# Packed constants, modulation weights loaded first, and three value projections moved into the opening of a two-layer decoder trunk

**Profiler page.** One profiled execution on the slowest core, in us unless ns is written; L12 is line 12 of the kernel. 1 busy time (PEld: TensorE's weight loads), 2 busy tenths in 40 slices (PEclk: granted clock), 3 DMA queues, 4 the chain that ended last, 5 costly groups with the idle time before them and its releaser, 6 DMA issues.

```text
span 1270.2 us, 29216 instructions; the slowest of 8 cores (1260.4 to 1270.2 us)
## 1 busy us (share of the span) xinstructions
PE 1170.9 (92%) x9320; PEld 654.7 (52%) x9320; DVE 833.7 (66%) x1488; ACT 732.8 (58%) x1235; POOL 668.0 (53%) x524
## 2 busy tenths in 40 slices
PE   0489999999999999999679999999999999979995
PEld 0246666666665666665535555544444444434442
DVE  0247777777777777777727666266776767775775
ACT  1476766777777677777424555366666666641222
POOL 2035767777766677777827667012222222124877
PEclk9999999999999999999879999999999999999998
DMA  9943444443330221231173653031311104020443
GB/s 162 268 89 46 68 68 68 68 68 60 47 52 14 35 35 35 35 52 35 35 166 95 195 159 108 10 68 35 67 35 34 35 2 83 2 84 30 154 166 117
DMA packets 21604, 94.66 MB, mean 75 GB/s; under 512 B 3280, under 2 KB 3536, under 8 KB 17744
## 3 DMA queue, kind: packets, MB, share of 16 engines
q0 software_dynamic: 10368, 55.71, 24.8%
q1 hardware_dynamic: 11088, 37.09, 8.7%
HBM read 123.33 MB, written 16.78 MB: 110 GB/s over the span
## 4 chain that ended last, share of the span: by engine, by line
PE 78%; DMA 9%; POOL 4%; DVE 3%; ACT 3%; issue 3%; DVEq 0%; ACTq 0%; SPq 0%; POOLq 0%
PE pair L728 11%; PE bank L755 9%; PE bank L796 8%; PE pair L532 8%; PE pair L543 8%; PE pair L558 8%; PE pair L521 8%; DMA sb_oT<-xT 3%; PE pair L813 3%; DMA sb_arena<-x 3%; PE pair L826 2%; PE bank L571 2%; DMA sb_oT<-ada_w 1%; POOL sb_arena L347 1%; DMA sb_arena<-hg_w_out 1%
## 5 line engine op out<-in xcount | busy, mean ns | idle before, releaser
L728 PE MATMUL pair<-sb_arena,sb_oT 128*128 128x512 bf16 x1024 | 230.6, 387 | 4.2 <-DMA sb_arena<-hg_w_out 4.2
L362 POOL TENSOR_TENSOR sb_arena<-sb_arena,sb_den 128x512 f32<-128x512 f32 x64 | 66.6, 1040 | 279.8 <-DVE sb_den L1349 279.8
L728 PEld LDWEIGHTS pair<-sb_arena,sb_oT 128*128 128x128 bf16 x1024 | 101.7, 99 | 127.1 <-issue 13.8
L1327 DVE TENSOR_TENSOR sb_arena<-sb_arena 128x1024 bf16<-128x1024 bf16 x124 | 92.6, 747 | 70.1 <-ACT sb_arena L1077 69.8
L1077 ACT ACTIVATE sb_arena<-pair 128x1024 bf16<-128x1024 f32 x124 | 126.6, 1021 | 20.6 <-PE pair L813 17.5
L347 POOL TENSOR_TENSOR sb_arena<-sb_arena 128x1024 f32<-128x1024 f32 x32 | 83.9, 2623 | 84.6 <-ACT sb_arena L1044 84.6
L521 PE MATMUL pair<-sb_hT,sb_arena 128*128 128x512 bf16 x512 | 123.2, 384 | 5.0 <-ACT sb_hT L897 4.8
L543 PE MATMUL pair<-sb_hT,sb_arena 128*128 128x512 bf16 x512 | 124.3, 387 | 3.1 <-DVE sb_arena L1169 3.1
L558 PE MATMUL pair<-sb_arena,sb_hT 128*128 128x128 bf16 x2048 | 124.8, 221 | 2.0 <-DMA sb_arena<-hg_w_qv 2.0
L532 PE MATMUL pair<-sb_hT,sb_arena 128*128 128x512 bf16 x512 | 123.6, 385 | 2.1 <-ACT sb_arena L907 2.1
L204 POOL TENSOR_TENSOR sb_arena<-sb_arena 128x512 f32<-128x512 f32 x64 | 67.2, 1050 | 107.9 <-DVE sb_arena L1178 103.1
(11 more groups left out here) (117 smaller groups left out, 2078.8 us busy)
## 6 DMA issues: line engine op xcount, KB each, us to landing
out<-sb_arena SPq DMA_DIRECT2D x32, 512.0 KB, 3.3
sb_oT<-ada_w POOLq DMA_DIRECT2D x12, 1024.0 KB, 15.0
sb_arena<-sw_w_in POOLq DMA_DIRECT2D x9, 1024.0 KB, 9.5
sb_arena<-hg_w_fz POOLq DMA_DIRECT2D x16, 512.0 KB, 8.8
sb_arena<-hg_w_qv POOLq DMA_DIRECT2D x16, 512.0 KB, 6.8
sb_arena<-x SPq DMA_DIRECT2D x16, 512.0 KB, 7.7
sb_arena<-out SPq DMA_DIRECT2D x16, 512.0 KB, 4.3
sb_oT<-xT POOLq DMA_DIRECT2D x3, 2048.0 KB, 42.8
```

What stands on the lines that cost most here:

```text
L728: mm = pe.matmul(banks[(tt % 2) * 2 + nb], oT[:, e, tt * 128:(tt + 1) * 128], w[:, nb * 512:(nb + 1) * 512], start=(e == 0), stop=(e == 15))
L1327: dve.tensor_tensor(p_, p_, Mk[o % 2][:, 1 - b, :, :].rearrange("p h t -> p (h t)"), ALU.mult).then_inc(pm1_ok, 1)
```

**Timings so far.**

| what | value |
|---|---|
| median of 3 runs | 1267.4 us (1266.75 to 1268.82) |
| span of the profiled execution, slowest core | 1270.2 us |
| spans of the 8 cores | 1260.4 to 1270.2 us |
| TensorE busy | 1170.9 us (92%) |
| VectorE busy | 833.7 us (66%) |
| ScalarE busy | 732.8 us (58%) |
| GpSimd busy | 668.0 us (53%) |

**Task.**

```
def hgrn2_mixer(h, w_in, w_out, lower_bound, norm_w):
    proj = jnp.einsum('btd,de->bte', h, w_in)
    q, fx, i, z = jnp.split(proj, 4, axis=-1)
    ...
    f = lb + (1.0 - lb) * jax.nn.sigmoid(fx)
    log_f = jnp.log(f)
    k = (1.0 - lb) * jax.nn.sigmoid(-fx)
    o = chunked_gated_recurrence(q, k, i, log_f)   # S_t = diag(f_t) S_{t-1} + k_t v_t^T ; o_t = S_t^T q_t
    o = rms_norm(o) * norm_w.astype(jnp.float32)
    o = o.reshape(B, T, BRANCH_WIDTH).astype(h.dtype) * jax.nn.silu(z)
    return jnp.einsum('bte,ed->btd', o, w_out)

def reference(...):
    c_act = jax.nn.silu(c)
    for layer in range(DEPTH):
        mod = jnp.einsum('bd,de->be', c_act, ada_w[layer]) + ada_b[layer]
        shift, scale, gate = jnp.split(mod[:, None, :], 3, axis=-1)
        h = x * (1.0 + scale) + shift
        if layer % N_MIXERS == 0:
            y = hgrn2_mixer(h, ...)
        else:
            y = swa_mixer(h, ...)
        x = layer_norm(DEEPNORM_ALPHA * x + (1.0 + gate) * y, ln_g[layer], ln_b[layer])
    return x
```

**Change tried.** Five small constants (`cT`, the bias of the modulation, the logits of the lower bound, the norm weight, the sinks) are packed by the host into one array of 105 columns and come in one load. The mask of the scan is written by VectorE and not loaded. The four blocks of modulation weights are the first loads of GpSimd's queue, the query and value weights of head 0 stand ahead of block 1 of `xT`, and the identity and the triangle come behind block 2. The value projections of units 1 to 3 leave the first period and are done in `pe_first`, into banks 4, 5 and 6, and their copies to SBUF are made in VectorE's opening.

```diff
...
-        cT = sb("cT", [128, 8])
+        cst = sb("cst", [128, 105])
+        cT = cst[:, 0:8]
+        adabT = cst[:, 8:40].rearrange("p (l a m) -> p l a m", l=2, a=2)
+        lbl = cst[:, 40:72].rearrange("p (h j) -> p h j", j=2)
+        nw = cst[:, 72:73]
+        esink = cst[:, 73:105]
...
 
         def pool_program():
 
-            pool.dma_start(out=ident_b[:], in_=ident_d).then_inc(ld_id, 16)
-            pool.dma_start(out=tri_b[:], in_=tri_d).then_inc(ld_tri, 16)
             pool_w_ada(ada0[0], ld_ada0[0], 0)
             pool_w_ada(ada0[1], ld_ada0[1], 1)
             pool_w_ada(ada0[2], ld_ada0[2], 2)
+            pool_w_ada(ada0[3], ld_ada0[3], 3)
             pool_xT(0)
-            pool_w_ada(ada0[3], ld_ada0[3], 3)
             pool_w_FZ(0)
+            pool_w_QV(0)
             pool_xT(1)
-            pool_w_QV(0)
             pool_xT(2)
+            pool.dma_start(out=ident_b[:], in_=ident_d).then_inc(ld_id, 16)
+            pool.dma_start(out=tri_b[:], in_=tri_d).then_inc(ld_tri, 16)
 
             pool.wait_ge(mod_half, 1)
             pool_xT(3)
@@ -428,12 +424,7 @@
 
 
         def sp_program():
-            sp.dma_start(out=cT[:], in_=cT_d).then_inc(ld_cst, 16)
-            sp.dma_start(out=adabT[:], in_=adabT_d.rearrange("p (l a m) -> p l a m", l=2, a=2)).then_inc(ld_cst, 16)
-            sp.dma_start(out=lbl[:], in_=lbl_d).then_inc(ld_cst, 16)
-            sp.dma_start(out=nw[:], in_=nw_d).then_inc(ld_cst, 16)
-            sp.dma_start(out=esink[:], in_=sink_d.partition_broadcast(128)).then_inc(ld_cst, 16)
-            sp.dma_start(out=smask[:], in_=smask_d).then_inc(ld_sm, 16)
+            sp.dma_start(out=cst[:], in_=cst_d).then_inc(ld_cst, 16)
             sp.wait_ge(ld_xT[3], 16)
             sp.dma_start(out=ident_f[:], in_=ident_d).then_inc(ld_idf, 16)
             for L in range(2):
@@ -631,7 +622,8 @@
             pe_T(base)
             pe_Z(base + 4, v_ok, base)
             pe_UU(base)
-            pe_V(base + 1, v_ok, base + 1)
+            if h > 0:
+                pe_V(base + 1, v_ok, base + 1)
             pe_Sc(base)
             pe_O(base - 1)
             pe_F(base + 5, qt_ok, base + 1)
@@ -649,7 +641,8 @@
                 pe_late_ada(h - 2)
             pe_UU(base + 1)
             pe_O(base)
-            pe_V(base + 2, v_ok, base + 2)
+            if h > 0:
+                pe_V(base + 2, v_ok, base + 2)
             pe_Z(base + 5, th_ok, base + 6)
             pe_F(base + 6, qt_ok, base + 2)
             pe_Sc(base + 1)
@@ -671,7 +664,7 @@
             pe_T(base + 3)
             if last:
                 pe_V(base + 3, qt_ok, base + 3)
-            else:
+            elif h > 0:
                 pe_V(base + 3, sz_ok, base + 7)
             pe_V(base + 4, th_ok, base + 8)
             pe_NM(base)
@@ -694,6 +687,14 @@
                     mm.then_inc(mod_half, 1)
             mm.then_inc(mod_ps, 1)
 
+        def pe_V_first(i, bank):
+
+            for t in range(4):
+                for dc in range(8):
+                    mm = pe.matmul(banks[bank][:, t * 128:(t + 1) * 128], hT[:, dc, (4 * i + t) * 128:(4 * i + t + 1) * 128],
+                                   wQV[0][:, 1, dc, :], start=(dc == 0), stop=(dc == 7))
+            mm.then_inc(v_ps, 1)
+
         def pe_first():
 
             pe.wait_ge(ld_FZ[0], 16)
@@ -701,14 +702,18 @@
             pe_Z(0, th_ok, 0)
             pe_V(0, th_ok, 0)
             pe_F(1, th_ok, 0)
+            pe_V_first(1, 4)
             pe_Z(1, th_ok, 2)
             pe_F(2, th_ok, 1)
+            pe_V_first(2, 5)
             pe_Z(2, sz_ok, 1)
             pe_F(3, v_ok, 1)
+            pe_V_first(3, 6)
             pe_Z(3, sz_ok, 2)
             pe_F(4, th_ok, 3)
             pe_Q(0, sz_ok, 4)
             pe.wait_ge(th_ok, 4)
+            pe.wait_ge(v_ok, 4)
 
         def pe_out(L, tt):
             i = L * 16 + tt
@@ -1094,11 +1099,11 @@
                     act_M(o + 1, (V % 16) // 2)
 
         def act_program():
-            act.wait_ge(ld_cst, 80)
-            act.activation(cact[:], cT[:], AF.Silu).then_inc(cact_ok, 1)
+            act.wait_ge(ld_cst, 16)
+            act.activation(cact[:], cT, AF.Silu).then_inc(cact_ok, 1)
             act.wait_ge(ldiff_ok, 1)
             act.activation(oml[:], lbm1[:], AF.Sigmoid, scale=-1.0).then_inc(oml_ok, 1)
-            act.activation(esink[:], esink[:], AF.Exp).then_inc(esink_ok, 1)
+            act.activation(esink, esink, AF.Exp).then_inc(esink_ok, 1)
             act.wait_ge(lbm1_ok, 1)
             act.wait_ge(esink_ok, 1)
             act.wait_ge(mod_ok, 2)
@@ -1158,7 +1163,8 @@
             dve.wait_ge(v_ps, U + 1)
             if U >= 8:
                 dve.wait_ge(o_ps, U - 7)
-            dve.tensor_copy(v_tm[U % 8].rearrange("p t n -> p (t n)"), banks[V_BANK[U % 4]]).then_inc(v_ok, 1)
+            bank = 3 + U if 1 <= U < 4 else V_BANK[U % 4]
+            dve.tensor_copy(v_tm[U % 8].rearrange("p t n -> p (t n)"), banks[bank]).then_inc(v_ok, 1)
 
         def dve_sz(U):
             if not 0 <= U < 64:
@@ -1259,7 +1265,8 @@
             dve_sz(base + 4)
             dve_mask(base)
             dve_kT(base + 1)
-            dve_V(base + 1)
+            if h > 0:
+                dve_V(base + 1)
             dve_qt(base + 1)
             dve_N(base + 1)
             dve_scan(base + 3)
@@ -1268,7 +1275,8 @@
             if 2 <= h <= 9:
                 dve_late_ada(h - 2)
             dve_sz(base + 5)
-            dve_V(base + 2)
+            if h > 0:
+                dve_V(base + 2)
             dve_kT(base + 2)
             dve_mask(base + 1)
             dve_N(base + 2)
@@ -1280,7 +1288,8 @@
             dve_scan(base + 4)
             dve_kT(base + 3)
             dve_qt(base + 3)
-            dve_V(base + 3)
+            if h > 0:
+                dve_V(base + 3)
             dve_scan(base + 5)
             dve_N(base + 3)
             dve_qt(base + 4)
@@ -1384,18 +1393,21 @@
             dve_o(63)
 
         def dve_program():
+            dve.memset(smask[:], 1.0).then_inc(sm_one, 1)
             dve.memset(onesm[:], 1.0 / 128.0)
+            dve.wait_ge(sm_one, 1)
+            dve.memset(smask[:, 0::128], 0.0).then_inc(sm_ok, 1)
             dve.memset(pT[0], 0.0)
             dve.memset(pT[1], 0.0).then_inc(set_ok, 1)
             dve.wait_ge(cact_ok, 1)
             dve.tensor_copy(cactb[:], cact[:])
             dve.tensor_copy(cbc[:], cact[:, :].unsqueeze(2).to_broadcast([128, 8, 128])).then_inc(cbc_ok, 1)
             dve.tensor_tensor(lbm1[:, :].unsqueeze(2), lbl[:, :, 0:1], lbl[:, :, 1:2], ALU.subtract).then_inc(ldiff_ok, 1)
-            dve.tensor_scalar(nwh[:], nw[:], 0.5, None, ALU.mult)
+            dve.tensor_scalar(nwh[:], nw, 0.5, None, ALU.mult)
             dve.wait_ge(oml_ok, 1)
             dve.tensor_scalar(lbm1[:], oml[:], -1.0, None, ALU.mult).then_inc(lbm1_ok, 1)
             dve.wait_ge(esink_ok, 1)
-            dve.tensor_scalar(esink[:], esink[:], 2.0, None, ALU.mult).then_inc(esink2_ok, 1)
+            dve.tensor_scalar(esink, esink, 2.0, None, ALU.mult).then_inc(esink2_ok, 1)
             dve.wait_ge(esink2_ok, 1)
             dve.wait_ge(mod_ps, 1)
             for part in range(2):
@@ -1405,14 +1417,17 @@
             dve_h0(0)
             dve_h0(1)
             dve_sz(0)
-            dve.wait_ge(ld_sm, 16)
+            dve.wait_ge(sm_ok, 1)
             dve_V(0)
             dve_scan(0)
             dve_h0(2)
+            dve_V(1)
             dve_sz(1)
             dve_h0(3)
+            dve_V(2)
             dve_sz(2)
             dve_scan(1)
+            dve_V(3)
             dve.wait_ge(ld_tri, 16)
             dve_sz(3)
             dve_qt(0)
...
```

More of the change, by code:

```diff
@@ L34, in build_program @@
     xT_d = din("xT", [4, 128, 8 * 512])
-    cT_d = din("cT", [128, 8])
+    cst_d = din("cst", [128, 105])
     adaw_d = din("ada_w", [12, 128, 4096])
     adab_d = din("ada_b", [2, 3 * D])
-    adabT_d = din("ada_bT", [128, 32])
     lng_d = din("ln_g", [2, D])
@@ L43, in build_program @@
     hgwo_d = din("hg_w_out", [4, 128, 4096])
-    lbl_d = din("lbl", [128, 16, 2])
-    nw_d = din("nw", [128, 1])
     swwi_d = din("sw_w_in", [9, 128, 4096])
     swwo_d = din("sw_w_out", [4, 128, 4096])
-    sink_d = din("sinkp", [1, 32])
     ident_d = din("ident", [128, 128])
     tri_d = din("tri", [128, 128])
-    smask_d = din("smask", [128, 512])
     dist_d = din("dist", [128, 256])
@@ L76, in build_program @@
         cbc = sb("cbc", [128, 8, 128], BF16)
-        adabT = sb("adabT", [128, 2, 2, 8])
-        lbl = sb("lbl", [128, 16, 2])
         oml = sb("oml", [128, 16])
         lbm1 = sb("lbm1", [128, 16])
-        nw = sb("nw", [128, 1])
         nwh = sb("nwh", [128, 1])
-        esink = sb("esink", [128, 32])
         den = [sb(f"den{i}", [128, 8]) for i in range(2)]
@@ L151, in build_program @@
         ld_xT = [sem(f"ld_xT{i}") for i in range(4)]
-        ld_sm, ld_idf, mod_half = sem("ld_sm"), sem("ld_idf"), sem("mod_half")
```

(21 more changed lines are left out.)

**Forecast.** The prediction took TensorE, never idle from 80 us on, to carry a lead from the opening to the end. Its terms, 1 + 5.8 + 1.6 - 2.5, about 6 us, gave 1261.5 us, range 1257.5 to 1266.5.

**Outcome.** Change in run time: -0.29%.

The kernel became faster, by less than the 6 us that were forecast. Over seven runs each, the median is 1266.43 us after and 1269.26 us before, 2.8 us less. The ratio is 0.9971, 95% interval 0.9960 to 0.9982, which is 3.7 us (2.3 to 5.1). Each set of seven holds one disturbed run, which counts in the median and not in the ratio. The profiled execution after took 1264.4 us with a span of 1263.4 us on its slowest core; the cores' spans run from 1254.2 to 1263.4 us.

The account below looks back on a forecast made before the run.

Parts of the forecast that it names:

- 5.8 us out of the first period: First period of layer 0: three value projections of 1.95 us leave the dense part, a gain of 5.8 us.
- 1.6 us for a query projection at full pace: First query: with the gap before it filled, it runs at about 1.95 us and not 3.56, gaining 1.6 us.
- 2.5 us given back: First period: transposes of units 1 to 3 come sooner than GpSimd has their keys, an estimated loss of 2.5 us.
- the 2.12 us ahead of the second gate projection: Opening: part of TensorE's 6.1 us idle between 60 and 80 us; the first moved value projection fits into it.
- the first query 1 us: Opening: earlier loads bring the first query projection, at 78.58 us before, 1 us earlier.
- weights first: Opening loads: with weights ahead, h of block 0 no longer waits 1.1 us of matmuls behind the last load.
- a lead won there should reach the end: First 110 us: TensorE is never idle from 80 us on, so a lead from the opening should last to the end.

**Why the gain was smaller than the forecast.**

The main cause of the gain is the move of the three value projections out of the first period of layer 0 into the opening. Made alone, it took 4.4 us off (ratio 0.9965, 0.9953 to 0.9978), as much as the whole change with 3.7 us (0.9971, 0.9960 to 0.9982). The load parts, that is the packed constants, the mask and the new order of loads together, made without it, gave 1.1 us (0.9991, 0.9980 to 1.0002), not told apart from nothing.

**The values: right in mechanism, nearly in size.** The forecast took 5.8 us out of the first period, 1.6 us for a query projection at full pace, and 2.5 us given back, 4.9 us in sum; the move alone measured 4.4 us. The pace is the part that the forecast saw best. Without the move, the stretch from the first query to the state update of unit 4 takes 36.9 to 37.0 us on 13 of 40 cores of five kernels, and 38.4 to 39.9 us on the other 27, whose granted clock falls to the lower level, 1.2 GHz, around the query; that is about 1.7 us. With the move it takes 34.3 to 34.4 us on all 24 cores of three kernels, and the granted clock is at the upper level, 2.4 GHz, from the first query to unit 4. So with the clock set aside the move shortened this stretch by 2.6 us, where 5.8 - 2.5 = 3.3 were forecast. What TensorE waits in it is 0.8 + 0.7 + 0.6 = 2.1 us on each of the eight cores after the change, but only 0.7 of it is the wait of a transpose for GpSimd's keys, which the forecast named; 0.8 is the wait for VectorE's scaled query and 0.6 the one for ScalarE's logarithm of the norm. One reading of idle time was slightly off: of the 2.12 us ahead of the second gate projection, 0.5 lie before 60 us.

**The start: not smaller than forecast, and not additive.** The forecast gave the first query 1 us. On the mean of eight cores it starts 3.1 us earlier with the load parts alone and 2.1 us earlier with the whole change, since the projections added to the opening then use up part of what the loads freed. Against a second profile of the same old opening, 0.9 us faster at this point, these are 2.2 and 1.2 us. The cause was not the one that the forecast put first: weights first, made alone, brought the first query 1.0 us in one comparison and 0.1 us in the other, the packed constants and the mask 2.4 and 1.5 us. At unit 4 the profiled lead of the whole change was 6.1 us; the forecast was about 6.

**The step that failed: "a lead won there should reach the end".** The forecast took this from TensorE being never idle from 80 us on, but the rows that say so end at 110 us. Later there are waits: in the kernel before, on its slowest core, VectorE waits 7.0 us for tiles of `x` and TensorE 4.2 us for output weights around the output projection of layer 0. In the two profiles the lead grew to 7.9 us at the start of that projection and was 6.2 us at the end, by the mean of eight cores. The part that is lost there belongs to the packed constants and the mask. From the start of that projection to the end the mean core takes 616.4 to 617.1 us in the three kernels with old constants (before, only the order changed, only the values moved), and 618.8 to 619.6 us in the three with packed constants (these and the mask alone, with the new order too, the whole change): about 2 us. Timed, the constants and the mask alone gave nothing (1.0005, 0.9990 to 1.0020).

Three places of loss are seen on the cores of the whole change. The last tile takes 16.1 to 16.3 us from the last weight load to the end and not 15.2: about 1.1 us, on all eight cores, because GpSimd's operation comes ahead of VectorE's and VectorE's takes 2.73 to 2.90 us and not 1.23. The second layer up to its output projection takes 0.6 us more on the mean. The first output tile of layer 0, which waits for the last output weights, takes 12.4 us to the next tile and not 11.8, on the mean of cores that differ by 6 us; this last difference is not told apart from the spread of the cores. Against these 2.3 us stand 0.6 us won in other places of the same stages.

The Trainium skill, page "SBUF — State Buffer", section "Who interferes with whom", says that a VectorE instruction with two inputs from SBUF contends with a GpSimd instruction that reads SBUF, and that the order of issue decides which of the two is blocked. The trace agrees with the order: the same two instructions took 1.23 and 3.30 us with VectorE first, and 2.90 and 2.34 us with GpSimd first.

That these losses weigh on the time fits the pair of kernels without the last four loads of output weights. There the last tile is long in both (16.4 to 16.6 and 16.2 to 16.3 us), the first output tile is short on all cores (8.6 to 9.1 us and 9.1 to 9.3), the lead at the output projection is 7.6 us, both take 616.8 to 616.9 us from there to the end, and the time differs by 6.5 us. As the interval of this difference overlaps with that of the 3.7 us, it supports the account and does not prove it.

**What the pair of profiles overstates.** The remaining difference, 6.2 us between the profiles against 3.7 us timed, lies partly in which execution was profiled. The mean span of the eight cores was 1264.6 us in the profile of before, but 1262.6 us over 20 timed runs of it and 1262.2 over 18 more; after, it was 1258.4 us in the profile and 1259.2 us over six timed runs, the profiled one among them. So by timed runs the mean core gained 3.0 to 3.4 us. One profile of each kernel can't settle a difference of 2 us.

**What stays open.** Packed constants and a mask written on chip make the heads from 2 on 2.0 us shorter, the second layer about 0.5 us longer and the last tile 1.1 us longer, while the order of loads alone changes none of these. Why was not shown, nor which of the two does it: the code of these stages is the same, and the small tiles take 420 bytes per partition before and after, so the large ones should keep their places in SBUF. The long last tile is no property of the packing either, since the kernel with old constants and fewer output weights to load has it too (16.4 to 16.6 us). It goes with the order in which two engines arrive.

**What to carry to other kernels.**

Work that stands in a stretch where TensorE is never idle is worth moving, with a free PSUM bank, into a stretch where TensorE waits for loads: three projections of 1.95 us brought 4.4 us. Part of that is pace: on all 24 cores with the move the clock stayed at the upper level from the query on, and where it fell without the move, the same stretch took about 1.7 us more than where it did not. A lead at the start is not yet a gain: look at every later stage that waits for transfers, or where VectorE and GpSimd take turns, and ask whether it starts earlier as a whole or only in part. Where the forecast is a few microseconds of 1267, compare the mean core over many runs, as one profiled execution lay 2 us off the mean of 20 others.

**What the runs showed of the hardware.**

A load of the sinks, 16 KB broadcast to 128 partitions, landed 12 us after its issue in the kernel before (2.90 and 15.08 us), and 22 us after it (2.92 and 24.96 us) with the new order of loads alone, where four blocks of modulation weights and not three stand ahead of the transposed input; packed with the other constants as one load of 105 columns it released its reader at 2.90 us, 1.8 us after the issue at 1.06. And the waits for DMA around the output projection of layer 0 differ from core to core: the first tile took 8.8 to 15.8 us in one execution of the kernel before. With half of the loads of the output weights left out, the first tile took 8.6 to 9.1 us, but VectorE's wait for tiles of `x` grew on the mean of eight cores from 4.5 to 7.5 us.
